# Prompt attention: query tiles in pairs, value products of 256 columns, and the chunk mask moved into the scores

**Profile.** The page is one execution under the profiler, slowest core; times in us unless marked ns, Lnnn a source line. Parts: engine busy times, 40 slices in busy tenths (PEclk is TensorE's granted clock), DMA queues, the critical chain, the costliest instruction groups (busy, mean ns, idle before and its releaser), DMA issues.

```text
span 2934.9 us, 40047 instructions
## 1 busy us (share of the span) xinstructions
PE 2787.1 (95%) x15094; PEld 2228.3 (76%) x15094; DVE 1777.0 (61%) x2533; ACT 1076.4 (37%) x1894; POOL 1023.7 (35%) x501
## 2 busy tenths in 40 slices
PE   7999999899999999999999999998899999999995
PEld 5985666678788887888789666667778888788884
DVE  3126777733644649888730477775256564788884
ACT  3224544433332333333332355443243323333333
POOL 2110000012644456777511100000145444567765
PEclk9999999999999999999999989999999999999997
DMA  5210000532334346343131100013323433654331
GB/s 203 62 55 14 23 8 25 156 122 79 126 111 150 142 163 250 131 144 128 59 114 55 47 15 15 16 46 127 129 93 133 150 131 123 256 174 139 129 118 72
DMA packets 164389, 310.68 MB, mean 106 GB/s; under 512 B 24704, under 2 KB 89504, under 8 KB 164256
## 3 DMA queue, kind: packets, MB, share of 16 engines
q1 hardware_dynamic: 159936, 301.82, 29.7%
q10 hardware_dynamic: 4320, 7.08, 0.7%
HBM read 206.42 MB, written 102.44 MB: 105 GB/s over the span
## 4 chain that ended last, share of the span: by engine, by line
PE 84%; DVE 7%; issue 3%; ACT 2%; POOL 2%; DMA 1%; ACTq 0%; SPq 0%; DVEq 0%; POOLq 0%
PE ps L2458 7%; PE ps L2462 7%; PE ps L2460 7%; PE ps L2134 7%; PE ps L2368 7%; PE ps L2369 6%; PE ps L2370 6%; PE ps L1990 5%; PE ps L1988 5%; PE ps L1989 5%; PE ps L2164 4%; PE ps L2187 4%; PE ps L2249 1%; PE ps L2106 1%; PE ps L2318 1%
## 5 line engine op out<-in xcount | busy, mean ns | idle before, releaser
L935 POOL TENSOR_TENSOR w_lo<-w_raw,w_hi 128x1024 fp32r<-128x1024 f32 (+2 forms) x32 | 70.0, 2192 | 1034.3 <-ACT w_hi L1091 1034.3
L2458 PE MATMUL ps<-wq_hi,sa_hi 128*128 128x512 f32 x896 | 350.2, 391 | 5.2 <-DVE x L1921 5.2
L2460 PE MATMUL ps<-wq_lo,sa_hi 128*128 128x512 f32 x896 | 349.8, 390 | 0.0
L2462 PE MATMUL ps<-wq_hi,sa_lo 128*128 128x512 f32 x896 | 349.8, 390 | 0.0
L1921 DVE TENSOR_TENSOR x<-ps,x 128x1024 f32<-128x1024 f32 x224 | 264.2, 1212 | 56.4 <-PE ps L2462 51.7
L1859 DVE TENSOR_TENSOR sa_lo<-ra,sa_hi 128x1024 fp32r<-128x1024 f32 x112 | 280.8, 2509 | 23.9 <-ACT sa_hi L1353 23.9
L975 POOL TENSOR_TENSOR wq_lo<-wsum,wq_hi 128x1024 fp32r<-128x1024 f32 x64 | 157.3, 2459 | 291.0 <-ACT wq_hi L1333 291.0
L1988 PE MATMUL ps<-w_hi,hT_hi 128*128 128x512 f32 (+2 forms) x672 | 248.5, 370 | 0.1
L1990 PE MATMUL ps<-w_hi,hT_lo 128*128 128x512 f32 (+2 forms) x672 | 246.2, 366 | 0.0
L1989 PE MATMUL ps<-w_lo,hT_hi 128*128 128x512 f32 (+2 forms) x672 | 245.1, 365 | 0.0
L1851 DVE TENSOR_TENSOR cq<-ps,cq 128x1024 f32<-128x1024 f32 x48 | 58.7, 1222 | 286.4 <-ACT cq L1394 244.2
(11 more groups left out here) (317 smaller groups left out, 6377.5 us busy)
## 6 DMA issues: line engine op xcount, KB each, us to landing
ra<-hidden_scratch SPq DMA_DIRECT2D x112, 512.0 KB, 3.3
hidden_scratch<-cq SPq DMA_DIRECT2D x94, 512.0 KB, 2.7
rq<-in_w_up_dram SPq DMA_DIRECT2D x64, 512.0 KB, 3.8
rq<-in_w_down_dram SPq DMA_DIRECT2D x64, 512.0 KB, 4.3
residual_scratch<-x SPq DMA_DIRECT2D x36, 512.0 KB, 5.1
x<-residual_scratch SPq DMA_DIRECT2D x36, 512.0 KB, 6.6
w_raw<-in_w_in_dram SPq DMA_DIRECT2D x16, 512.0 KB, 4.9
mixer_scratch<-omixT SPq DMA_DIRECT2D x16, 512.0 KB, 2.6
```

The costliest lines, as they stand in the source:

```text
L2458: pe.matmul(out, ah[:, k, :], bh[:, k * 512:(k + 1) * 512], start=new and k == 0, stop=False, skip_group_check=True)
L2460: pe.matmul(out, ah[:, k, :], bl[:, k * 512:(k + 1) * 512], start=False, stop=False, skip_group_check=True)
L2462: last = pe.matmul(out, al[:, k, :], bh[:, k * 512:(k + 1) * 512], start=False, stop=final and k == 1, skip_group_check=True)
```

**Starting point.**

- median of 3 runs: 2941.55 us (2939.71 to 2943.75)
- profiled execution, time / span: 2936.66 / 2934.9 us
- TensorE busy (PE): 2787.1 us, 95%
- VectorE busy (DVE): 1777.0 us, 61%
- ScalarE busy (ACT): 1076.4 us, 37%
- chain that ended last: PE 84%, DVE 7%, issue 3%, ACT 2%
- attention of layer 0, 300 to 540 us of the span: PE busy 232.32, DVE 182.25, ACT 117.90 of 240.00 us
- granted TensorE clock from 300 to 500 us: 1.00
- mask products of latent scores (L2136), layer 0: x64
- copy of a transposed chunk by VectorE (L1620, 512 columns): 690 ns

**Reference program.**

```python
# forgetting attention (fox): 4 heads of 64, causal, logits += cum_q - cum_k
# latent attention (mla): 8 heads, keys of 64 + 32, mask by chunks of 64 frames
mask = (pos_k[None, :] // CHUNK) <= (pos_q[:, None] // CHUNK)
p = jax.nn.softmax(jnp.where(mask, logits, NEG_INF), axis=-1)
return jnp.einsum('bhqk,bkhd->bqhd', p.astype(v.dtype), v)
# sliding window (swa): 4 heads of 64 over this chunk and the two before it, with a sink
```

**Modification.** From tile 2 on, tiles go in pairs (2 and 3, 4 and 5, 6 and 7). The units of the two tiles alternate head by head; two such units are a job. A job's probabilities are transposed together, with the blocks of both tiles for the same keys side by side, so that one value product takes 256 columns; the last key block of the second tile stays at 128. The first two chunks of a job are transposed ahead of the scores of the step, the others behind them, and VectorE and ScalarE copy in the same order. The move of a group's values to omixT comes one step later, ahead of the maximum. The window heads stay single. The latent chunk mask is no longer a product: eight more rows of kTm (ones in the second half of a block) and of qTm (-1e30 for the first half of the queries of the tile), loaded by DMA, carry it in the scores. VectorE's wait ahead of a unit's maximum is now for the last chunk of the job that holds the unit four before: `dve.wait_ge(pt_mm.sem, pt_mm.at(l, chunks_of(JOB_OF[UNIT_OF[n - 4]])[-1][0] + 1))`.

```diff
+QK_X = QK_M + 8
...
 UNITS = []
 for _t in range(NPT):
-    _fox, _swa = tile_units("fox", _t), tile_units("swa", _t)
-    _rest = [("q1", _t, 0, 0)] + _fox[:2] + [("q2", _t, 0, 0)] + _fox[2:] + _swa
-    if _t == NPT - 1:
-        _rest[-2:-2] = [("q1", NPT, 0, 0)]
-        _rest.append(("q2", NPT, 0, 0))
-    UNITS += _rest + tile_units("mla", _t)
+    if joined(_t) != _t:
+        continue
+    _last = _t + 2 == NPT
+    if _t < 2:
+        _fox, _swa = tile_units("fox", _t), tile_units("swa", _t)
+        UNITS += [("q1", _t, 0, 0)] + _fox[:2] + [("q2", _t, 0, 0)] + _fox[2:] + _swa + tile_units("mla", _t)
+        continue
+    _fox = [u for both in zip(tile_units("fox", _t), tile_units("fox", _t + 1)) for u in both]
+    _mla = [u for both in zip(tile_units("mla", _t), tile_units("mla", _t + 1)) for u in both]
+    UNITS += [("q1", _t, 0, 0)] + _fox[:2] + [("q2", _t, 0, 0), ("q1", _t + 1, 0, 0)] + _fox[2:4]
+    UNITS += [("q2", _t + 1, 0, 0)] + _fox[4:] + tile_units("swa", _t) + tile_units("swa", _t + 1)
+    UNITS += _mla[:-4] + [("q1", NPT, 0, 0)] * _last + _mla[-4:] + [("q2", NPT, 0, 0)] * _last
...
+def in_pair(u):
+
+    return UNITS[u][0] != "swa" and UNITS[u][1] >= 2
+
+
+
+
+JOBS, GROUPS = [], []
 for _u in ATTN:
-    if UNITS[_u][3] == 1 and UNITS[_u][2] % 2:
+    _kind, _t, _h, _n = UNITS[_u]
+    _second = in_pair(_u) and _t % 2 == 1
+    if _second:
+        JOBS[-1].append(_u)
+    else:
+        JOBS.append([_u])
+    if _second or in_pair(_u) and _n == 1 and _h % 2:
         GROUPS[-1].append(_u)
     else:
         GROUPS.append([_u])
 GROUP_OF = {_u: g for g, us in enumerate(GROUPS) for _u in us}
-
-TILE_END = [sum(1 for us in GROUPS if UNITS[us[0]][1] <= _t) for _t in range(NPT)]
+JOB_OF = {_u: j for j, us in enumerate(JOBS) for _u in us}
+
+
+
+
+JOB_BLOCKS, JOB_CHUNK0, PLACE = [], [], {}
+_chunks = 0
+for _us in JOBS:
+    _blocks = [(_u, g, b) for g in range(UNITS[_us[0]][3]) for b in key_blocks(_us[0]) for _u in _us]
+    _blocks += [(_us[1], g, UNITS[_us[1]][1]) for g in range(UNITS[_us[0]][3])] if len(_us) == 2 else []
+    JOB_BLOCKS.append(_blocks)
+    JOB_CHUNK0.append(_chunks)
+    for _i, _b in enumerate(_blocks):
+        PLACE[_b] = (_chunks + _i // 4, _i % 4)
+    _chunks += (len(_blocks) + 3) // 4
+NCHUNK = _chunks
...
-def chunks_of(u):
-    blocks = [(g, b) for g in range(UNITS[u][3]) for b in key_blocks(u)]
-    return [(CHUNK0[u] + i, blocks[4 * i:4 * i + 4]) for i in range((len(blocks) + 3) // 4)]
+def job_ending(u):
+
+    return JOB_OF[u] if 0 <= u < len(UNITS) and u in JOB_OF and JOBS[JOB_OF[u]][-1] == u else None
+
+
+def chunks_of(j):
+    blocks = JOB_BLOCKS[j]
+    return [(JOB_CHUNK0[j] + i, blocks[4 * i:4 * i + 4]) for i in range((len(blocks) + 3) // 4)]
+
+
+def chunks_at(i, behind):
+
+    j = job_ending(i - LAG_T)
+    return [] if j is None else chunks_of(j)[2:] if behind else chunks_of(j)[:2]
...
-        kTm = at("kTm", HT, [QK_M, MLA_H, NPT * P])
+        kTm = at("kTm", HT, [QK_X, MLA_H, NPT * P])
...
-        qTm = [at(f"qTm{i}", RING + 24576 + i * 4096, [QK_M, MLA_H, P]) for i in range(2)]
+        qTm = [at(f"qTm{i}", RING + 24576 + i * 4096, [QK_X, MLA_H, P]) for i in range(2)]
...
                 load(wukv[:].rearrange("p h e d -> p (h e d)"), a["w_ukv"][l], tables_in)
+                load(kTm[QK_M:QK_X], c["mask_mla_k"].unsqueeze(1).broadcast_to([NPT, MLA_H, NPT * P]), tables_in)
+
+                def query_mask(t):
+                    load(qTm[t % 2][QK_M:QK_X], c["mask_mla_q"][t].unsqueeze(1).broadcast_to([NPT, MLA_H, P]), qmask_in)
+
+                query_mask(0)
+                sp.wait_ge(qmask_in.sem, qmask_in.at(l, 16))
+                query_mask(1)
...
-                for t in range(NPT - 1):
+                def store_mix(t):
                     sp.wait_ge(o_ev.sem, o_ev.at(l, TILE_END[t]))
                     load(mix_d[t], omixT[t % 2][:].rearrange("p k n -> p (k n)"), mix_out[t % 2])
+
+                for t in range(NPT - 2):
+                    store_mix(t)
+                    sp.wait_ge(qmask_in.sem, qmask_in.at(l, 16 * (t + 2)))
+                    query_mask(t + 2)
...
+                    if i > LAG and group_ending(i - LAG - 1) is not None:
+                        n = group_ending(i - LAG - 1)
+                        kind, _, h0, _ = UNITS[GROUPS[n][0]]
+                        tiles = tiles_of(n)
+                        pairs = sum(UNITS[u][3] for u in GROUPS[n]) // (2 * len(tiles))
+                        dve.wait_ge(pv_mm.sem, pv_mm.at(l, n + 1))
+                        c0 = {"fox": 0, "mla": 2, "swa": 6}[kind] + h0 // 2
+                        for k, t in enumerate(tiles):
+                            if t >= 2 and n == TILE_FIRST[t]:
+                                dve.wait_ge(mix_out[t % 2].sem, mix_out[t % 2].at(l, 16 * (t // 2)))
+                            last = nc.vector.tensor_copy(
+                                omixT[t % 2][:, c0:c0 + pairs, :].rearrange("p k n -> p (k n)"),
+                                bank(6 + n % 2)[:, k * pairs * P:(k + 1) * pairs * P])
+                        last.then_inc(o_ev.sem, 1)
...
-                            q, keys, mask = qTm[t % 2][:, h, :], kTm[:, h, :], mmaskB
+                            q, keys, mask = qTm[t % 2][:, h, :], kTm[:, h, :], None
...
-                def probs_transposes(u):
-                    n = ATTN[u]
-                    pe.wait_ge(norm_ok.sem, norm_ok.at(l, n + 1))
-                    tiles = key_blocks(u)
-                    for ch, blocks in chunks_of(u):
+                def probs_transposes(chunks):
+                    for ch, blocks in chunks:
+                        pe.wait_ge(norm_ok.sem, norm_ok.at(l, max(ATTN[u] for u, _, _ in blocks) + 1))
                         if ch >= 2:
                             done = pt_act if ch % 2 else pt_dve
                             pe.wait_ge(done.sem, done.at(l, ch // 2))
-                        for i, (g, b) in enumerate(blocks):
+                        for i, (u, g, b) in enumerate(blocks):
+                            tiles = key_blocks(u)
                             c0 = (g * len(tiles) + b - tiles[0]) * P
-                            last = pe.transpose(bank(4 + ch % 2)[:, i * P:(i + 1) * P], pbuf[n % 4][:, c0:c0 + P],
+                            last = pe.transpose(bank(4 + ch % 2)[:, i * P:(i + 1) * P], pbuf[ATTN[u] % 4][:, c0:c0 + P],
                                                 identF[:])
                         last.then_inc(pt_mm.sem, 1)
 
                 def values(n):
 
 
-                    kind, t, h0, _ = UNITS[GROUPS[n][0]]
+                    us = GROUPS[n]
+                    kind, t, _, _ = UNITS[us[0]]
                     if n >= 2:
                         pe.wait_ge(o_ev.sem, o_ev.at(l, n - 1))
-                    heads = [(u, g) for u in GROUPS[n] for g in range(UNITS[u][3])]
+                    step = len(tiles_of(n))
+                    heads = [(u, g) for u in us[::step] for g in range(UNITS[u][3])]
                     tiles = key_tiles(kind, t)
-                    for ch, _ in chunks_of(GROUPS[n][-1])[-2:]:
+                    for ch, _ in chunks_of(JOB_OF[us[-1]])[-2:]:
                         done = pt_act if ch % 2 else pt_dve
                         pe.wait_ge(done.sem, done.at(l, ch // 2 + 1))
+                    vals = {"fox": Vf, "swa": Vs, "mla": Vm}[kind]
                     for k in range(0, len(heads), 2):
                         for b in tiles:
                             for r in range(2):
                                 u, g = heads[k + r]
                                 h = UNITS[u][2] + g
-                                ch, i = divmod(g * len(tiles) + b - tiles[0], 4)
-                                vals = {"fox": Vf, "swa": Vs, "mla": Vm}[kind]
+                                ch, i = PLACE[u, g, b]
                                 vh = h // 2 if kind == "swa" else h
-                                last = pe.matmul(bank(6 + n % 2)[64 * r:64 * r + 64, k // 2 * P:(k // 2 + 1) * P],
-                                                 vals[:, b, vh * HD:(vh + 1) * HD],
-                                                 ptb[(CHUNK0[u] + ch) % NPTB][:, i * P:(i + 1) * P],
-                                                 start=(b == tiles[0]), stop=(b == tiles[-1]))
+                                out = bank(6 + n % 2)[64 * r:64 * r + 64, k // 2 * P:(k // 2 + step) * P]
+                                last = pe.matmul(out, vals[:, b, vh * HD:(vh + 1) * HD],
+                                                 ptb[ch % NPTB][:, i * P:(i + step) * P], start=(b == tiles[0]),
+                                                 stop=(b == tiles[-1]), skip_group_check=True)
+                        if step == 2:
+                            for r in range(2):
+                                u, g = heads[k + r]
+                                h, second = UNITS[u][2] + g, us[us.index(u) + 1]
```

(116 more changed lines are left out.)

2 lines of the change are left out of this document (removed).

**Predicted.** TensorE was taken to bound the attention (busy 232 of 240 us in layer 0). Mask products -17, fewer value bursts -5 and new waits +17 us summed to about -5 us: 2936 us, range 2921 to 2951.

**Outcome.** New time over old: 1.0256, so slower.

The kernel takes 3017.01 us (3010.44 to 3021.11, 4 runs) against 2940.63 us of the kernel before on the same chip: 1.0256 times as long, 95% interval 1.0232 to 1.0280. That is 76 us, or 2.6%, slower.

The account below looks back on a forecast made before the run.

Parts of the forecast that it names:

- the wait for transposes of the same step: Latent pairs, both attentions: a pair's first maximum waits, opening TensorE gaps of 1.4 us (5 times a layer) or 0.4 (7 times).
- the prediction's way to a slower end: Attention: the same-step wait opens its full 1.4 us at all twelve latent pairs of a layer; kernel ends near 2951 us.
- each passage to the four window units: From the forget heads to four window units: a gap of about 1.5 us at each of three passages.
- The mask products: Latent scores: dropping 128 mask products, 64 a layer, at about 0.13 us each, saves 17 us.
- The value products of 256 columns save nothing by themselves: Attention's value products: a record costs time in proportion to its columns, 0.054 us, so wider products alone gain nothing.
- fewer bursts give 5 us: Attention: 39 value bursts for 57 in a layer, 36 fewer in all at 0.15 us once each, save 5 us.
- the mask transfers have slack: Before the attention: the mask transfers have slack; no time is added for them in the sum.

**Why the prediction was wrong.**

The prediction was 2936 us, 5 us faster, with a range of 2921 to 2951; measured were 3017 us, 76 slower. **The main cause of the outcome has two halves of about equal size: the new order of the units (37 us by itself) and a maximum that waits for transposes of its own step (39 us when taken away). The prediction had a small price for the second and none for the first, nor for the lower clock that follows both.** That the two add up to 76 us is arithmetic on separate runs, each against its own neighbour; the mask rows give back 6, so some 6 us more stay unassigned. The attention from tile 2 on, in the profiled execution of each kernel (us; idle is TensorE's):

| kernel | layer 0: length, idle, mean clock | layer 1: length, idle, mean clock |
|---|---|---|
| before | 263.7, 9.7, 1.00 | 264.0, 10.0, 1.00 |
| changed | 304.2, 38.0, 0.94 | 310.4, 36.9, 0.91 |
| changed, with six probability buffers | 289.4, 27.1, 0.95 | 285.0, 27.2, 0.97 |
| before, with the new order alone | 286.2, 15.8, 0.95 | 283.0, 15.8, 0.96 |

In the changed kernel idle time grew by 55 us over both layers. Its lower clock costs up to 46 us more (an estimate: 0.06 of 304 and 0.09 of 310 us), against which stand fewer records.

**Half the loss is the order of the units.** The prediction took the pair order as free. The kernel before with nothing changed but that order (heads of two tiles alternating, two sets of query units close together, four window units in a row) took 2975.9 us for 2938.7: 37 us. The trace shows how. Where the second tile's queries are made, TensorE has nothing left but their transposes; it waits 1.61 us for scaled probabilities, and behind that gap the clock falls from 1.00 to 0.50 for some 17 us of full work. The clock also falls at the window units of tiles 4 and 5 and at the last latent units, and at the same three places in layer 1. From tile 2 on, the attention of layer 0 grew by 22.5 us: 6.1 of idle time and 16.5 of longer busy time, of which the clock explains some 14 (an estimate: 0.05 of 286 us). In the kernel before, the granted clock of that stretch was 1.00 throughout. The Trainium skill, page "TensorE: Matmul & The Clock Gate", section "HAM oscillation — how this bites in real kernels", says that waits between bursts of matmuls can send the array back to its lower clock, so that each burst begins slow. This trace agrees that it can, with forget scores of 3.78 us for 1.98 in the work behind such a wait; the waits of the page's example last about 3 to 5 us, and here 1.61 us stood ahead of the fall. The prediction priced every gap by its own length and the clock not at all: that step failed most.

**The other half is the wait for transposes of the same step, with the copies behind it.** The prediction named this wait: a pair's first maximum can't start until the job of its own step is transposed, which opens about 1.4 us ahead of the next job. The gap is there, 1.42 us. But it gave only 0.4 us to the places where a value burst follows, and in tiles 6 and 7 it is 1.38 there. It had left out ScalarE: its copy of the fourth chunk stands behind the exponential, which stands behind the late maximum, and the values need that copy. (That the gap might open in full where values follow was the prediction's way to a slower end, priced at 2951 us, but by way of VectorE alone.) It also gave each passage to the four window units 1.5 us; in tiles 6 and 7 that passage has gaps of 1.59, 1.18 and 3.18 us. With six probability buffers for four, so that the wait looks two steps back, the kernel took 2978 us, 39 less, and the gap of 1.42 us ahead of a job shrank to 0.29 us. With four buffers and only the copies moved ahead of maximum and exponential it took 2982 us, and no value burst waited. Both together gave 2978: it is one loop. In the changed kernel TensorE's idle time from tile 2 on rose by 28.3 us in layer 0 and by 26.9 in layer 1, where the prediction had 8.5 a layer, and the lower clock added more.

**What six buffers leave isn't the order alone.** The 38 us that they leave over the kernel before match the 37 us of the order in size, but the table shows another make-up: with six buffers TensorE is idle for 11 us more a layer than with the order alone, and busy for 8 to 9 us less. So transposing by jobs costs idle time, which the wider products, the fewer bursts and the missing mask products about pay back. No run has the jobs without the rest.

**The mask products were worth a third of what was forecast.** Forecast: 0.13 us each, 17 us for 128. The mask rows alone in the kernel before gave 5.8 us (ratio 0.9982). The 0.15 us from the start of a mask product to the value products were not its price: without it, scores to values still took 1.60 us for 1.65, since 0.10 us stay between the two kinds of product. The prediction had set aside 0.02 for that. It also took the price at one place for all: only 25 of the 48 mask products of tiles 2 to 7 have value products behind them, and ahead of transposes removing one gained 0.06 us or nothing.

**The value products of 256 columns save nothing by themselves.** This was right: 28 records in 3.04 us, 0.109 each, against 0.054 at 128 columns. That fewer bursts give 5 us was not measured alone. **That the mask transfers have slack** was right as well, as far as the kernel before shows: with the mask rows alone it is faster, not slower.

Some things stay open. Spreading the window units, with six buffers, made the kernel slower (3003 us): some of the spread units now open gaps of their own, up to 3.11 us, so their standing in a row is not what is wrong, but the units themselves aren't cleared. How the 37 us of the order divide among its three places was not tried by runs. That the clock fell because of the gaps is read from what stands ahead of the falls, not shown by a run that fills a gap; and the length of a gap alone doesn't decide it (see the last section).

**What to carry to other kernels.**

A reordering that keeps every instruction can cost as much as a new wait: before making pairs of units for the sake of wider products, check in a run of the order alone that TensorE has work in every step, and give a plan with new gaps on TensorE a price for the clock, which with the new order alone was about twice that of the gaps themselves (25 to 12 us over both layers, the first an estimate). When a wait moves work later on one engine, follow what stands behind it in the queues of all engines; here ScalarE's copy, behind the exponential, set the value products. And a product's price is what the timeline loses when it goes, not the time from its start to the next start.

**What the runs showed of the hardware.**

In three places among the forget and window heads of layer 0, gaps of 1.59 us (changed kernel), 1.61 and 1.33 us (order of the units alone) were followed by the lower clock, and it stayed at 0.50 for up to 17 us while TensorE was busy 5.00 of 5.00 us. At the last latent units two gaps close together, 1.56 and 1.51 us, were followed by it in both kernels. The length of the gap alone doesn't decide: in the changed kernel gaps of 1.4 us between latent heads were followed by no fall, nor was one of 1.59 us at 488 us with the order alone, nor one of 1.64 us near the end of the attention in the kernel before. Nor does the same sequence always bring a fall: ahead of the same window units of tiles 4 and 5 stands the same gap of 1.11 us with six probability buffers and in a run that besides put a job's later chunks into the next step, and the clock from 380 to 400 us was 0.74 in the first and 1.00 in the second. What else it takes was not tried.

Where the two value products of a pair of heads run in the two halves of the output rows, a record's time is proportional to its columns (0.054 and 0.109 us for 128 and 256) and a burst costs 0.15 us once, from bursts of 28 records in 1.68 us and of 8 in 0.59. A bfloat16 mask product of 128 columns behind float32 scores costs 0.05 us where value products follow, though they start 0.15 us behind it: without it, 0.10 us stay between scores and values. Where transposes follow, it costs 0.06 us at one place and nothing at most.
